# Memory K/V projection of a two-layer decoder moved into the background queue of the layer before

## What was changed

The inline projection at the head of a layer becomes a generator, `mem_prep_gen`. For layer 0 it is run through in place; for layer 1 it is put in `bgq` before the MLP of layer 0. Its three buffers (weights, normalised memory, memory) are now parts of `oT`, under the one key `memscr`; its weights come by a DMA of their own and no longer through the ring; its accumulations use bank 7. The load of memory for layer 0, which stood ahead of those of `rope` and `x`, is now recorded inside the generator, after them.

```diff
@@ -295,10 +295,10 @@
         uT = [qkflat[:, i * 2048:(i + 1) * 2048].rearrange("p (j t) -> p j t", j=4) for i in range(2)]
         rT = [qkflat[:, 4096 + i * 512:4096 + (i + 1) * 512] for i in range(2)]
         ostage = qkflat.bitcast(F32)
-        memT = vt[:].rearrange("p a b c -> p (a b c)").bitcast(F32).rearrange("p (c t) -> p c t", c=8)
-        memn = qk[:, 2, :].rearrange("p (c t) -> p c t", c=8)
+        mkvw = oflat[:, 0:4096].rearrange("p (k c) -> p k c", k=8)
+        memn = oflat[:, 4096:6144].rearrange("p (c t) -> p c t", c=8)
+        memT = oflat[:, 6144:10240].bitcast(F32).rearrange("p (c t) -> p c t", c=8)
         VKEYS = [("v", i) for i in range(16)] + ["vones"]
-        KH0KEYS = [("kh", 0, tt) for tt in range(NT)] + [("kaug", 0)]
 
         ident = cb[:, 0:128]
         ones = cb[:, 128:256]
@@ -376,7 +376,7 @@
         wq = []
         for l in range(DEPTH):
             base = l * NTILE_L
-            wq += [base + i for i in range(14)]
+            wq += [base + i for i in range(1, 14)]
             for half in range(2):
                 wq += [base + 14 + c for c in range(8)]
                 wq += [base + 22, base + 23]
@@ -403,7 +403,6 @@
 
         DMA("sp", cb[:], cb_d, "c_cb", [], ["cb"])
         DMA("sp", gcol[:], g_d, "c_g", [], ["gcol"])
-        DMA("sp", memT, memT_d.rearrange("(c p) t -> p c t", p=128), "mem", [], VKEYS)
         DMA("sp", rope[:], rope_d, "c_rope", [], ["rope"])
         xv = xT_d.rearrange("(c p) t -> p c t", p=128)
         for tt in range(NT):
@@ -480,6 +479,41 @@
                         [("x", c, tt), ("tmpB", tb), "gcol"], [("h", c, tt)])
                 if c % 2 == 1:
                     yield
+
+        def mem_prep_gen(l):
+            DMA("pool", oflat[:, 0:4096], ws_d[l * NTILE_L, :, 0:4096], "wmk", [], ["memscr"])
+            DMA("sp", memT, memT_d.rearrange("(c p) t -> p c t", p=128), "mem", [], ["memscr"])
+            yield
+            bk = bank("N")
+            for c in range(8):
+                si = nxt("sq", 2)
+                ACT(sq[si][:, 0:256], memT[:, c, :], AF.Square, ["memscr"], [("sq", si)])
+                MM(banks[bk][:, 0:256], ones, sq[si][:, 0:256], c == 0, c == 7, [("sq", si), "cb"], [("ps", bk)])
+                yield
+            tb = nxt("tmpB", 2)
+            TS(tmpB[tb][:, 0:256], banks[bk][:, 0:256], 1.0 / D, EPS, ALU.mult, ALU.add, [("ps", bk)], [("tmpB", tb)])
+            ACT(tmpB[tb][:, 0:256], tmpB[tb][:, 0:256], AF.Ln, [("tmpB", tb)], [("tmpB", tb)])
+            ACT(tmpB[tb][:, 0:256], tmpB[tb][:, 0:256], AF.Exp, [("tmpB", tb)], [("tmpB", tb)], scale=-0.5)
+            yield
+            gidx = l * 3 + 1
+            for c in range(8):
+                STT(memn[:, c, :], memT[:, c, :], gcol[:, gidx * 8 + c:gidx * 8 + c + 1], tmpB[tb][:, 0:256], ALU.mult, ALU.mult,
+                    ["memscr", ("tmpB", tb), "gcol"], ["memscr"])
+                if c % 4 == 3:
+                    yield
+            for ch in range(2):
+                bk = bank("N")
+                for kc in range(8):
+                    MM(banks[bk][:, 0:256], mkvw[:, kc, ch * 128:(ch + 1) * 128], memn[:, kc, :], kc == 0, kc == 7, ["memscr"], [("ps", bk)])
+                ACT(kmh[0:64, 2 * ch, :], banks[bk][0:64, 0:256], AF.Copy, [("ps", bk)], [("kmh", 2 * ch)])
+                COPY("dve", kmh[0:64, 2 * ch + 1, :], banks[bk][64:128, 0:256], [("ps", bk)], [("kmh", 2 * ch + 1)])
+                yield
+            for mt in range(2):
+                bk = bank("N")
+                for kc in range(8):
+                    MM(banks[bk][:, 0:256], memn[:, kc, mt * 128:(mt + 1) * 128], mkvw[:, kc, 256:512], kc == 0, kc == 7, ["memscr"], [("ps", bk)])
+                ACT(vm[:, mt, :, 0:64], banks[bk][:, 0:256].rearrange("p (h d) -> p h d", h=4), AF.Copy, [("ps", bk)], [("vm", mt)])
+                yield
 
         def norm_tile(tt, gidx):
             bgq.append((tt, norm_gen(tt, gidx)))
@@ -576,24 +610,13 @@
           for l in range(DEPTH):
               chk('h', hT[:], hall)
 
-              wM, wMk = w_next(0)
-              if l > 0:
-                  DMA("sp", memT, memT_d.rearrange("(c p) t -> p c t", p=128), "mem", [], VKEYS)
-              rmsnorm(memT, lambda c, tt: VKEYS, memn, lambda c, tt: KH0KEYS, l * 3 + 1, 256)
-              wMv = wM[:, 0:4096].rearrange("p (k c) -> p k c", k=8)
-              for ch in range(2):
-                  bk = bank("S")
-                  dense(bk, 256, [wMv[:, kc, ch * 128:(ch + 1) * 128] for kc in range(8)], [memn[:, kc, :] for kc in range(8)], [wMk] + KH0KEYS)
-                  ACT(kmh[0:64, 2 * ch, :], banks[bk][0:64, 0:256], AF.Copy, [("ps", bk)], [("kmh", 2 * ch)])
-                  COPY("dve", kmh[0:64, 2 * ch + 1, :], banks[bk][64:128, 0:256], [("ps", bk)], [("kmh", 2 * ch + 1)])
-              for mt in range(2):
-                  bk = bank("S")
-                  dense(bk, 256, [memn[:, kc, mt * 128:(mt + 1) * 128] for kc in range(8)], [wMv[:, kc, 256:512] for kc in range(8)], [wMk] + KH0KEYS)
-                  ACT(vm[:, mt, :, 0:64], banks[bk][:, 0:256].rearrange("p (h d) -> p h d", h=4), AF.Copy, [("ps", bk)], [("vm", mt)])
+              if l == 0:
+                  for _ in mem_prep_gen(0):
+                      pass
               MEMSET("pool", vt[:, :, :, 64:128], 1.0, [], VKEYS)
               if l == 0:
                   rmsnorm(xT, xk, hT, hk, 0, S)
-              MEMSET("pool", accA, 0.0, [], ["accA"])
+              MEMSET("pool", accA, 0.0, [], ["accA", "memscr"])
               for g in range(3):
                   d = DIL[g]
                   nblk = 16 // d
@@ -660,7 +683,7 @@
                           ACT(tmpC[tc_][64:128, :], tmpC[tc_][64:128, :], AF.Exp, [("tmpC", tc_)], [("tmpC", tc_)], scale=-1.0)
                           COPY("dve", tmpC[tc_][0:64, :], tmpC[tc_][64:128, :], [("tmpC", tc_)], [("tmpC", tc_)])
                           TT("dve", oT[hd * 64:(hd + 1) * 64, 0, tsl], accA[0:64, hd, tsl], tmpC[tc_][0:64, :], ALU.mult,
-                             ["accA", ("tmpC", tc_)], [("o", 0, hd)])
+                             ["accA", ("tmpC", tc_)], [("o", 0, hd), "memscr"])
                           yield
               bgq.append((-1, a_final_gen()))
               if dbg == 'oA':
@@ -819,6 +842,8 @@
               if dbg == 'x1':
                   bg_flush()
               chk('x1', xT[:], [])
+              if l + 1 < DEPTH and not dbg:
+                  bgq.append((-2, mem_prep_gen(l + 1)))
               seq = [(g, tt) for g in range(8) for tt in range(NT)]
               wst = {}
               prev = None
```

## What the kernel has to compute

```python
def memory_attn(q, mem_n, w_mkv):
    kv = (mem_n @ w_mkv).reshape(B, M, 2, N_HEADS_M, HEAD_DIM)
    s = jnp.einsum('bshd,bmhd->bhsm', q, kv[:, :, 0]).astype(jnp.float32)
    p = jax.nn.softmax(s, axis=-1)
    o = jnp.einsum('bhsm,bmhd->bshd', p.astype(q.dtype), kv[:, :, 1])
    return o.reshape(B, S, WIDTH_M)

def hybrid_layer(x, mem, ...):
    h = rms_norm(x, g_mix)
    z = h @ w_in                      # q/k/v of A and B, q of M, gates
    o_a = dilated_mixer(...); o_b = moba_attn(...)
    o_m = memory_attn(q_m * scale, rms_norm(mem, g_mem), w_mkv)
    y = gate0 * (o_a @ w_pa) + gate1 * (o_b @ w_pb) + gate2 * (o_m @ w_pm)
    x = x + y @ w_o
    hm = rms_norm(x, g_mlp)
    return x + jnp.square(jax.nn.relu(hm @ w_up)) @ w_down
# x: 8 x 2048 x 1024, mem: 8 x 256 x 1024, two layers, then a final rms_norm
```

## Baseline

| | before |
|---|---|
| median of 3 runs | 2619.62 us (2615.51 to 2620.33) |
| profiled execution, its own time | 2620.45 us |
| its span (slowest core) | 2618.6 us |
| spans of the 8 cores | 2604.3 to 2618.6 us |
| mean granted clock of the cores | 0.919 to 0.924 |
| TensorE busy | 2299.3 us (88%) |
| VectorE, ScalarE, GpSimd busy | 1073.8, 959.9, 674.0 us |
| chain that ended last | PE 79%, ACT 7%, issue 5%, DVE 5%, DMA 2% |

### Its profile

How to read it: one execution, slowest core, us unless ns; L and a number is a source line. 1 busy time by engine, 2 the same in 40 slices (tenths; PEclk the granted TensorE clock), 3 DMA queues, 4 the chain that set the end, 5 groups by cost and what they waited for, 6 DMA issues and landing times.

```text
span 2618.6 us, 37573 instructions; the slowest of 8 cores (2604.3 to 2618.6 us)
## 1 busy us (share of the span) xinstructions
PE 2299.3 (88%) x11452; PEld 1039.0 (40%) x11452; DVE 1073.8 (41%) x1758; ACT 959.9 (37%) x1801; POOL 674.0 (26%) x617
## 2 busy tenths in 40 slices
PE   3897877889899899999949978878997989999996
PEld 1454333334334344444415433332443434444442
DVE  3556245123433443344545563242334334433446
ACT  3434765752231311111324356768223221111114
POOL 1332022014132233323214222020332422333231
PEclk7997889779999999999969789787999999999998
DMA  7001000014334212212111000000451431122113
GB/s 197 13 13 22 4 17 16 1 33 77 63 69 75 42 33 37 45 33 46 20 33 22 17 13 6 12 16 1 72 94 33 77 65 33 33 37 45 33 33 129
DMA packets 25937, 108.67 MB, mean 42 GB/s; under 512 B 2416, under 2 KB 4592, under 8 KB 20240
## 3 DMA queue, kind: packets, MB, share of 16 engines
q0 software_dynamic: 14400, 85.99, 18.1%
q1 hardware_dynamic: 11344, 20.28, 2.4%
HBM read 183.86 MB, written 8.39 MB: 73 GB/s over the span
## 4 chain that ended last, share of the span: by engine, by line
PE 79%; ACT 7%; issue 5%; DVE 5%; DMA 2%; POOL 1%; ACTq 0%; DVEq 0%; SPq 0%; POOLq 0%
PE ps L328 71%; PE ps L326 8%; ACT pT L334 2%; ACT sq L332 2%; DMA xT_sb<-xT 2%; DVE hT L346 1%; ACT tmpC L332 1%; DVE km L680 1%; POOL qk L337 1%; DVE tmpA L337 1%; DVE xT_sb L337 0%; ACT tmpC L334 0%; DVE oT L337 0%; DVE tmpB L337 0%; DVE oT L346 0%
## 5 line engine op out<-in xcount | busy, mean ns | idle before, releaser
L328 PE MATMUL ps<-hT,wr 128*128 128x512 bf16 x4480 | 1049.1, 386 | 28.4 <-DVE oT L337 8.2
L328 PEld LDWEIGHTS ps<-hT,wr 128*128 128x128 bf16 x4480 | 442.6, 99 | 573.9 <-issue 74.1
L337 DVE TENSOR_TENSOR xT_sb<-ps,xT_sb 128x512 f32<-128x512 f32 x576 | 396.9, 691 | 566.8 <-PE ps L328 543.6
L328 PE MATMUL ps<-qk,wr 128*128 128x512 bf16 (+1 forms) x2592 | 580.2, 380 | 39.0 <-DVE xT_sb L337 21.4
L332 ACT ACTIVATE qk<-ps 128x512 bf16<-128x512 f32 (+2 forms) x296 | 175.4, 595 | 707.5 <-PE ps L328 676.9
L337 POOL TENSOR_TENSOR qk<-qk 128x512 bf16<-128x512 bf16 x256 | 266.7, 1042 | 615.2 <-PE ps L328 410.5
L328 PEld LDWEIGHTS ps<-qk,wr 128*128 128x128 bf16 x2592 | 253.6, 98 | 348.9 <-issue 52.3
L334 ACT ACTIVATE pT<-ps 128x512 bf16<-128x512 f32 (+2 forms) x736 | 327.0, 490 | 108.0 <-PE ps L326 74.4
L337 POOL TENSOR_TENSOR qk<-tmpA,tmpB 64x512 bf16<-64x512 f32 x96 | 167.0, 1740 | 541.2 <-DVE tmpB L337 461.7
L326 PE MATMUL ps<-pT,vt 128*128 128x512 bf16 (+2 forms) x780 | 251.6, 349 | 52.8 <-ACT pT L334 50.2
L328 PE MATMUL ps<-qk 72*128 72x512 bf16 (+5 forms) x672 | 262.1, 402 | 0.0
(11 more groups left out here) (58 smaller groups left out, 1442.6 us busy)
## 6 DMA issues: line engine op xcount, KB each, us to landing
wr<-wstream POOLq DMA_DIRECT2D x42, 1024.0 KB, 8.5
wr<-wstream POOLq DMA_DIRECT2D x32, 960.0 KB, 8.0
xT_sb<-xT SPq DMA_DIRECT2D x4, 2048.0 KB, 11.5
outT<-oT SPq DMA_DIRECT2D x32, 256.0 KB, 2.4
wr<-wstream POOLq DMA_DIRECT2D x14, 512.0 KB, 5.4
wr<-wstream POOLq DMA_DIRECT2D x12, 256.0 KB, 6.1
vt<-memT SPq DMA_DIRECT2D x2, 1024.0 KB, 8.7
rope_sb<-rope SPq DMA_DIRECT2D x1, 1024.0 KB, 19.7
```

The lines of the kernel that those rows point to most:

```text
L328: s.op("pe", lambda e: e.matmul(out, lhsT=lhsT, rhs=rhs, start=start, stop=stop), reads, writes)
L337: s.op(eng, lambda e: e.tensor_tensor(out=out, in0=in0, in1=in1, op=op), reads, writes)
```

## Expected

The start before the first projection and the boundary between the layers were taken to bound the kernel, with TensorE in program order. Start +44, boundary -18 and background +27 sum to +53 us, so 2672 us, range 2650 to 2690.

## Measured

Run time went up by 1.4%.

| | before | after |
|---|---|---|
| median | 2618.13 us (10 runs) | 2658.2 us (9 runs) |
| ratio of after to before | | 1.0144, 95% interval 1.0132 to 1.0156 |
| profiled execution, its own time | 2620.45 us | 2649.37 us |
| its span, slowest core | 2618.6 us | 2647.8 us |

The change makes the kernel 1.44% slower, about 38 us; 2672 was forecast, with 2650 to 2690 as the range. In some executions the cores of one die show a lower clock and take longer; the interval leaves these out, the medians do not.

What follows compares the result with a forecast made beforehand.

Steps and rivals of the forecast that it cites:

- Start: Before the first projection: memory, loaded behind x, lands at about 65 us; its work delays the last x norm to 109, +44 us.
- Boundary: Between the layers: GpSimd's memsets and the query-key weights behind them start near 1334.1 instead of 1352.5 us, -18 us.
- Background: Layer 1's memory work, queued: TensorE stands 15 us for chained loads; matmuls 5, waits 6, lowered clock 1; +27 us.
- The alternative that the prediction named: Whole kernel: start costs nothing, background hides its loads, 11 us remain; 2613 us; faster by over 0.2% 0.03, within 0.2% 0.02.

## Looking back

### Why the direction was right and one term was not

**The main cause of the slower kernel is the order of the first loads.** The memory tokens are now loaded behind four chained loads of x, yet the memory work still stands first in the program of every compute engine. The first projection begins at 115.4 us instead of 67.5, +47.9. In the changed kernel with that load and its weights put ahead again, it begins at 68.0, and the kernel takes 2609.1 us against 2618.0, where it otherwise takes 2658.2. In the kernel before, with nothing but this load moved behind x, it begins at 108.6 and the kernel takes 2660.4.

**Start: +44 forecast, +47.9 measured.** The prediction let memory land at 65 us, which was near (its first square could begin at 63.4 but for a table load of 1.28, and began at 64.7), gave the memory work 17 us, and let three norms of x of 9.1 us pass before the last one. These three took 26 us and not 27, but the memory work took 22.2. Its four sums go through one bank, so that each waits for the copy of the one before: TensorE idles 0.6 to 1.3 us between them, and they ran in 1.9 us each. With four banks, in the kernel before with only its memory load moved behind x, the same work took 17.8 us.

**Boundary: -18 forecast, -18.5 measured.** The prediction said that GpSimd's memsets, and the weights issued behind them, set the first projection of layer 1 and move up by the length of the memory work. They did. The remaining 11.5 us are those memsets and that load.

**Background: +27 forecast, +11.1 measured; this is the step that failed.** The prediction said that the first square is queued one dense step after the loads, "so TensorE, in order, stands about 15 us". The loads do follow one another, as it said: 8.9 us from the issue of the weights to that of memory. But it took the place of an instruction in the program for its time. GpSimd had no work in the down products, so that it issued the weight load at 919.48 us, while TensorE began the product that stands ahead of it in the program at 930.54; both loads had landed when the square came. With the work put at a step where GpSimd's squaring waits for an up product just ahead of the load, TensorE did stand 13.79 us, and the MLP took 509.5 us instead of 495.4. There the background work cost 25.2 us in all, against the 27 forecast. So the price was right and its condition not met. The 11.1 us that remain are the 40 short matmuls, an estimated 5 us, a wait of 3.0 for the scalings (about 6 were put for waits), and 2.7 us of matmuls at the lower clock: with only layer 0's loads put ahead, 24 of these matmuls of 512 columns and eight of 256 took 8.1 us and not 11.2, and the MLP 492.7. The forecast had 1 us for the clock, and only behind a stall. The alternative that the prediction named, for a kernel that is not slower, had the loads hidden and 11 us left of this work, as measured; its other half, a start that costs nothing, was off by 48.

The Trainium skill's page "PSUM — Partial Sum Buffer" (Engine vs sequencer instructions) says that ScalarE, VectorE and GpSimd work their queues strictly first in, first out; the trace agrees, and shows what follows from it: each engine is in order by itself and can be 11 us ahead of another. The Trainium skill's page "DMA: Bandwidth & Descriptors" (Rules for kernel authors) advises to issue a DMA early and to wait for it late. The runs agree: with both loads at the MLP's head and the compute at the step where it had stalled, the MLP took 492.7 us and not 509.5.

**Left out: layer 0's attention, 10.5 us shorter.** The change takes one use of a two-bank ring of PSUM out of the program ahead of this attention, so that each use of the ring in it falls on the other bank; layer 1 loses one use too, which brings the ring back to where it was there. Passing over one bank ahead of it in the changed kernel brought 8.2 us of it back, and doing so in the kernel before took 8.9 off. So the ring's position is shown as the cause of most of it. Which instructions meet on a bank was not looked for. Attention of layer 1 took 3.6 us more with the change, and up to 9.2 more in the experiments on it, with the ring as before; that too stays open. An idle start as the cause is ruled out: with the load alone moved in the kernel before, attention took 775.2 us, against 776.2.

So the direction and the two terms of the start and the boundary were right, and that the sum lies only 14 us above the median is in part luck. In the profiled execution the errors are +3.9 us at the start, -0.5 at the boundary and -15.9 in the background, and -10.5, +3.6 and -1.0 in three stretches that had no term, which gives +32.6 us in place of +53. That execution is the fastest of its kernel; the medians differ by 40, and where the rest of the difference lies is not known.

### What to carry to other kernels

When a load is folded into the routine that uses it, look at what now stands ahead of it in its queue; here chained loads of data that is needed later cost 48 us, against 18 us that the change was worth at the boundary. To price a wait in an in-order program, ask where each engine is in time, not where the instruction stands: an engine that is idle until a load issues it early, one that has just been given dependent work does not. A helper that takes a buffer from a rotating ring shifts every later user of it, until another one shifts it back; when a stage changes that the diff doesn't touch, compare the positions of the rings.

### What the runs showed of the hardware

TensorE came out of waits on the lower of its two clocks. After 13.79 us of idle time eight 128x512 matmuls took 3.62 us at a granted clock of 0.50, 1.2 GHz, twice the 1.89 us they take at 2.4 GHz. In the changed kernel, behind norm steps in which it never waited over 2.54 us at a time, the granted clock was 0.54 for the next 6.5 us. With a second stretch of the kind (0.88 over 14 us) it cost the MLP 2.7 us, measured against a kernel with the same queue whose granted clock was 0.75 and 1.00 around the same instructions. The Trainium skill's page "TensorE: Matmul & The Clock Gate" (HAM oscillation — how this bites in real kernels) describes a fall to half rate after a wait for a DMA; the row after the 13.79 us agrees.

Which of two PSUM banks a ring starts with was worth 8 to 9 us of 776 in a stage of the same instructions, as means over eight cores that differ by up to 11 us among themselves.
